# Finishing all token tiles under the last two experts, with the tokens of these two stored over them

### Which function is being tuned?

```python
def reference(...):
    ...
        h = h + gt1 * rms_norm(mix, g_post_mix[l])

        hn = rms_norm(h, g_pre_ffn[l]) * (1.0 + sc2) + sh2
        y = hierarchical_moe(hn, ...)
        h = h + gt2 * rms_norm(y, g_post_ffn[l])
    return h

def hierarchical_moe(h, ...):
    ...
    def expert_block(args):
        xblk, e = args
        return (jax.nn.silu(xblk @ w_gate_e[e]) * (xblk @ w_up_e[e])) @ w_down_e[e]

    yb = lax.map(expert_block, (xb, block_e))
    y = jax.ops.segment_sum(yb.reshape(P, D).astype(f32) * row_w[:, None], row_tok,
                            num_segments=N + 1)[:N]
    return y.reshape(Bsz, S, D).astype(h.dtype)
```

### Which lines change?

The share rows in DRAM get one place for each token and share (`y_d` has 2 x 1024 rows). An expert's result is now scattered there by GpSimd, an indirect DMA through a second table `idyt`, in which empty slots hold a number out of bounds that is skipped; the gathers of the experts' inputs skip empty slots too. Before that, `y_d` is filled with finite rows (`x`) during the mixer. The residual is also stored to `h_d`, and the weights of the shares to `w_d`. The shares of all tiles are loaded by plain DMA once the results of experts 0 to 29 have landed; their sums, norms and output additions are issued on VectorE and ScalarE among the last steps of experts 30 and 31. The tokens of these two experts are finished apart, in slot order (`ly`): own share from PSUM or `yy`, other share gathered from `y_d`, residual from `h_d`. They are scattered over the output after all tiles are stored. In the last expert's step, `silu` and `a_prod` move behind the last two weight pieces, and the table products on TensorE are split into more and smaller ones.

```diff
-        hb = at("hb", [P, 2, D], F32, o + 10)
-        Y1 = at("Y1", [P, NT, D], F32, o + 42)
-        Y2 = at("Y2", [P, NT, D], F32, o + 74)
-        yo = at("yo", [P, NT, D], F32, o + 106)
-        ysq = at("ysq", [P, D], F32, o + 138)
+        Yt = at("Yt", [P, NT, 2, D], F32, o + 10)
+        hb = at("hb", [P, 2, D], F32, o + 106)
+        ly = at("ly", [P, 2, D], F32, o + 114)
+        hs = [at("hs0", [P, D], F32, o + 162), at("hs1", [P, D], F32, o + 122)]
+        ysq = at("ysq", [P, D], F32, o + 154)
...
-        y_d = dram("y_d", (NCOL * BLK, D))
+        y_d = dram("y_d", (2 * S, D))
+        h_d = dram("h_d", (S, D))
+        w_d = dram("w_d", (2 * S, 2))
...
+        LATE = (E - 2, E - 1)
+        LANDED = [32 if t < N_ADD else 48 for t in range(NT)]
...
+                for y_half in (y_d[0:S], y_d[S:2 * S]):
+                    sp.dma_start(y_half[bass.ts(t, P), :], xrows[bass.ts(t, P), :]).then_inc(Z["s_xr1"], 16)
...
+                sp.dma_start(h_d[t * P:(t + 1) * P, :], hh[:, t % 2]).then_inc(Z[f"s_hst{t % 2}"], 16)
...
+            def both_shares(t):
+
+                for k in range(2):
+                    sp.dma_start(Yt[:, t, k], y_d[k * S + t * P:k * S + (t + 1) * P, :]).then_inc(s_Y[t], 16)
+
+            sp.wait_ge(Z["s_yst"], 16 * LATE[0])
+            for t in range(NT):
+                if t % 2 == 0 and t < 6:
+                    sp.wait_ge(Z["s_plo"], n - 2 + t // 2)
+                if t == 6:
+                    sp.wait_ge(Z["s_pc"], n - 4)
+                both_shares(t)
+                if t >= N_ADD:
+                    sp.dma_start(hb[:, t - N_ADD], h_d[t * P:(t + 1) * P, :]).then_inc(s_Y[t], 16)
+
             for t in range(N_ADD, NT):
-                residual(t, 0)
+                sp.wait_ge(Z["s_fin"], t + 1)
+                sp.dma_start(outv[t], Yt[:, t, 0]).then_inc(Z["s_hst0"], 16)
+            sp.wait_ge(Z["s_hst0"], 128 + 16 * (NT - N_ADD))
+            sp.wait_ge(s_out, 16 * (N_ADD + 2))
...
-                act.wait_ge(Z["s_ycp"], e + 1)
-                act.dma_start(y_d[row, :], yy[0:BLK, :]).then_inc(Z["s_yst"], 16)
...
-                else:
-                    silu(e, b, 6 * E - 4)
                 h(6)
                 h(7)
+                if last_x:
+                    silu(e, b, 6 * E - 4)
...
+            square(0, 0)
+            square(1, 1)
             a_high(E - 1, 1)
-            y_store(E - 2, bass.ts(E - 2, BLK), 6 * E - 2)
-            y_store(E - 1, bass.ts(E - 1, BLK), 6 * E)
+            y_out(E - 2, 6 * E - 2)
+            root(0, 2)
+            square(2, 2)
+            act.wait_ge(Z["s_ycp"], E - 1)
+            act.wait_ge(Z["s_wd"], 48)
+            do(ly[:, 0], yy[:], ACT.Copy, scale=lw[:, 0, 0:1]).then_inc(Z["s_ly"], 1)
+            square(3, 3)
+            root(2, 4)
+            act.wait_ge(Z["s_pc"], 6 * E)
+            do(ly[:, 1, 0:HALF], A[6][:, :], ACT.Copy, scale=lw[:, 1, 0:1])
+            do(ly[:, 1, HALF:D], A[7][:, :], ACT.Copy, scale=lw[:, 1, 0:1]).then_inc(Z["s_ly"], 1)
+            for t0 in (4, 6):
+                square(t0, t0)
+                square(t0 + 1, t0 + 1)
+                root(t0, t0 + 2)
+            for k in range(2):
+                act.wait_ge(Z["s_ysq"], NT + k)
+                act.wait_ge(Z["s_ysum"], NT + k + 1)
+                do(ysq[:], ly[:, k], ACT.Square, accum_out=lss[:, k:k + 1]).then_inc(Z["s_ysq"], 1)
+            act.wait_ge(Z["s_ysq"], NT + 2)
+            do(lsd[:], lss[:], ACT.Sqrt, scale=1.0 / D, bias=eps).then_inc(Z["s_ysd"], 1)
...
+                        for a in range(2):
+                            last = mm(A[0][:, 0:E], Aoh[:, k, t, :], Mtok[:, k, t, a],
+                                      t == 0 and k == 0 and a == 0, t == NT - 1 and k == 1 and a == 1, skip_group_check=True)
...
+                last = mm(A[3][:, 0:E], Aoh[:, 1, t, :], M12[:, 1, t], t == 0, t == NT - 1)
+            last.then_inc(Z["s_slots"], 1)
...
+            own.link(V.tensor_scalar(c32[:, 0], A[0][:, 0:E], 0.0, float(4 * S), ALU.is_equal, ALU.mult))
+            V.scalar_tensor_tensor(idxt[:, 0:E], A[0][:, 0:E], -1.0, c32[:, 0], ALU.add, ALU.add).then_inc(Z["s_tabd"], 1)
+            dve.wait_ge(Z["s_tabd"], 1)
+            dve.wait_ge(Z["s_slots"], 2)
+            own.link(V.scalar_tensor_tensor(idyt[:, 0:E], A[3][:, 0:E], float(S), idxt[:, 0:E], ALU.mult, ALU.add))
...
-            def destinations():
...
+            weights()
...
-                else:
-                    a_prod(e, b)
                 l_(6)
                 l_(7)
+                if last_x:
+                    a_prod(e, b)
...
+            def shares(t, landed):
+                dve.wait_ge(s_Y[t], landed)
+                V.scalar_tensor_tensor(Yt[:, t, 0], Yt[:, t, 1], wts[:, 1, t:t + 1], Yt[:, t, 0], ALU.mult, ALU.add).then_inc(Z["s_ysum"], 1)
...
+            def late_sum(k):
+                dve.wait_ge(Z["s_ly"], k + 1)
+                dve.wait_ge(Z["s_oth"], 16 * (k + 1))
+                V.scalar_tensor_tensor(ly[:, k], xg[:, k], lw[:, k, 1:2], ly[:, k], ALU.mult, ALU.add).then_inc(Z["s_ysum"], 1)
+
+            def late_row(k):
+                own.link(V.scalar_tensor_tensor(ly[:, k], ly[:, k], lrs[:, k:k + 1], rows[:, 3], ALU.mult, ALU.mult))
+                dve.wait_ge(Z["s_wd"], 80)
+                V.tensor_tensor(ly[:, k], ly[:, k], hs[k][:], ALU.add).then_inc(Z["s_fin"], 1)
+
+            for t in range(3):
+                shares(t, LANDED[t])
             a_low(E - 1, 1)
-            destinations()
+            shares(3, LANDED[3])
+            for t0 in (0, 2, 4):
+                roots(own, t0, t0 + 2, t0 // 2 + 1)
+                for t in (t0, t0 + 1):
+                    scaled(t).then_inc(Z["s_fin"], 1)
+                if t0 < 4:
+                    shares(t0 + 4, LANDED[t0 + 4])
+                    shares(t0 + 5, LANDED[t0 + 5])
+            dve.wait_ge(Z["s_wd"], 48)
+            late_sum(0)
+            late_sum(1)
+            roots(own, 6, 8, 4)
+            for t in (6, 7):
+                whole(t)
+            inverse(own, lss, lsd, lrs, lms, NT + 2, NT // 2 + 1)
+            own.link(V.tensor_tensor(lrs, lrs, lms, ALU.mult))
+            for k in range(2):
+                late_row(k)
...
+            def scatter(e, col):
+
+                pool.wait_ge(Z["s_ycp"], e + 1)
+                PL.tensor_copy(idyc[:], idyt[:, col]).then_inc(Z["s_idy"], 1)
+                pool.wait_ge(Z["s_idy"], e + 1)
+                settle(pool)
+                PL.indirect_dma_start(out=y_d[:, :], out_offset=bass.IndirectOffsetOnAxis(ap=idyc[:], axis=0), in_=yy[:], in_offset=None,
+                                      bounds_check=2 * S - 1, oob_is_err=False).then_inc(Z["s_yst"], 16)
...
+            for e in range(2, 5):
+                pool.wait_ge(Z["s_xTp"], 2 * e - 2)
+                gather(e, bass.ds(e, 1), e % 2)
+            pool.wait_ge(Z["s_L"], NT + 1)
+            PL.dma_start(w_d.rearrange("(a p) c -> p a c", p=P), wpair[:].rearrange("p k t c -> p (k t) c")).then_inc(Z["s_wd"], 16)
+            pool.wait_ge(Z["s_tabd"], 2)
+            with pool.Fori(0, (E - 6) // 2) as i:
...
+                    scatter(i * 2 + b, bass.ds(i * 2 + b, 1))
+                    e = i * 2 + (5 + b)
+                    pool.wait_ge(Z["s_xTp"], 4 * i + (2 * b + 8))
+                    gather(e, bass.ds(e, 1), 1 - b)
+            scatter(E - 6, bass.ds(E - 6, 1))
+            pool.wait_ge(Z["s_xTp"], 2 * E - 4)
+            gather(E - 1, bass.ds(E - 1, 1), 1)
+            pool.wait_ge(Z["s_wd"], 16)
+            for k, e in enumerate(LATE):
+                PL.indirect_dma_start(out=lw[:, k], out_offset=None, in_=w_d[:, :],
+                                      in_offset=bass.IndirectOffsetOnAxis(ap=idyt[:, e:e + 1], axis=0),
+                                      bounds_check=2 * S - 1, oob_is_err=False).then_inc(Z["s_wd"], 16)
+            for e in range(E - 5, LATE[0]):
+                scatter(e, bass.ds(e, 1))
+
+            def old_rows(k):
+                PL.indirect_dma_start(out=hs[k][:], out_offset=None, in_=h_d[:, :],
+                                      in_offset=bass.IndirectOffsetOnAxis(ap=idxt[:, LATE[k]:LATE[k] + 1], axis=0),
+                                      bounds_check=S - 1, oob_is_err=False).then_inc(Z["s_wd"], 16)
+
+            def other_shares(k):
+
+                pool.wait_ge(Z["s_yst"], 16 * LATE[k])
+                PL.indirect_dma_start(out=xg[:, k], out_offset=None, in_=y_d[:, :],
+                                      in_offset=bass.IndirectOffsetOnAxis(ap=ido[:, k:k + 1], axis=0),
+                                      bounds_check=2 * S - 1, oob_is_err=False).then_inc(Z["s_oth"], 16)
+
+            pool.wait_ge(Z["s_wd"], 48)
+            old_rows(0)
+            other_shares(0)
+            pool.wait_ge(Z["s_pc"], 6 * E - 2)
+            old_rows(1)
+            for t in range(NT):
+                pool.wait_ge(s_Y[t], LANDED[t])
```

(148 more changed lines are left out.)

71 lines of the change are left out of this document (41 added, 30 removed).

### What does the profiler show before the change?

The page is one execution under the profiler, slowest core; times in us unless marked ns, Lnnn a source line. Parts: engine busy times, 40 slices in busy tenths (PEclk is TensorE's granted clock), DMA queues, the critical chain, the costliest instruction groups (busy, mean ns, idle before and its releaser), DMA issues.

```text
span 1423.6 us, 19448 instructions
## 1 busy us (share of the span) xinstructions
PE 1323.8 (93%) x6491; PEld 1101.4 (77%) x6491; DVE 988.0 (69%) x1266; ACT 780.5 (55%) x924; POOL 237.8 (17%) x157
## 2 busy tenths in 40 slices
PE   5899999989999998999999799999999999999950
PEld 5777786878888887787887588888888888888840
DVE  5687780035655665446658798888888888888957
ACT  4621134244444443534323487778888887777833
POOL 0022222111111110343000111111111111112014
PEclk9999999999999999999999899999999999999985
DMA  9446322222222223554354799999999999999959
GB/s 376 172 148 222 119 52 70 93 70 74 71 66 66 66 66 125 186 212 152 119 192 175 249 354 409 410 410 410 410 410 410 410 410 410 410 410 410 410 190 293
DMA packets 196036, 346.03 MB, mean 243 GB/s; under 512 B 12359, under 2 KB 62599, under 8 KB 195997
## 3 DMA queue, kind: packets, MB, share of 16 engines
q1 hardware_dynamic: 179840, 287.25, 54.5%
q0 software_dynamic: 7776, 28.32, 5.7%
q10 hardware_dynamic: 8380, 29.97, 5.2%
HBM read 303.54 MB, written 41.96 MB: 243 GB/s over the span
## 4 chain that ended last, share of the span: by engine, by line
PE 88%; DVE 6%; ACT 3%; DMA 1%; issue 1%; POOL 0%; SPq 0%; ACTq 0%; DVEq 0%
PE bank L882 83%; PE bank L1215 2%; PE bank L1240 1%; DVE el L1857 1%; DMA adab<-in_w_ada_dram 1%; ACT gt L498 1%; DVE yo L1949 1%; DVE acc L1358 1%; DMA Y<-y_d,dest 0%; PE bank L1127 0%; DVE ov L1542 0%; PE bank L894 0%; DVE yo L1932 0%; DVE hnl L1437 0%; POOL Y L2056 0%
## 5 line engine op out<-in xcount | busy, mean ns | idle before, releaser
L1857 DVE TENSOR_TENSOR el<-raw,eh 128x2048 fp32r<-128x2048 f32 x192 | 432.3, 2285 | 50.9 <-ACT eh L498 50.6
L498 ACT ACTIVATE eh<-raw 128x2048 fp32r<-128x2048 f32 x192 | 361.6, 1913 | 52.0 <-DMA raw<-in_w_exp_up_dram 40.6
L882 PE MATMUL bank<-hnh,wh 128*128 128x512 f32 x576 | 231.6, 402 | 5.0 <-DVE hnl L1437 4.5
L882 PE MATMUL bank<-hnh,wl 128*128 128x512 f32 x576 | 228.9, 397 | 0.0
L882 PE MATMUL bank<-hnl,wh 128*128 128x512 f32 x576 | 228.0, 396 | 0.0
L882 PE MATMUL bank<-eh,xTh 128*128 128x512 f32 x512 | 206.5, 403 | 1.4 <-DVE xTl L1861 1.4
L882 PE MATMUL bank<-el,xTh 128*128 128x512 f32 x512 | 200.4, 391 | 0.0
L1984 POOL TENSOR_TENSOR wl<-raw,wh 128x1024 fp32r<-128x1024 f32 x41 | 102.8, 2508 | 481.8 <-ACT wh L498 481.8
L882 PE MATMUL bank<-eh,xTl 128*128 128x512 f32 x512 | 159.1, 392 | 0.0
L882 PEld LDWEIGHTS bank<-hnh,wh 128*128 128x128 f32 x576 | 109.1, 189 | 33.9 <-issue 10.5
L882 PEld LDWEIGHTS bank<-hnh,wl 128*128 128x128 f32 x576 | 109.0, 189 | 21.4
(11 more groups left out here) (285 smaller groups left out, 2065.5 us busy)
## 6 DMA issues: line engine op xcount, KB each, us to landing
raw<-in_w_exp_gate_dram SPq DMA_DIRECT2D x64, 1024.0 KB, 12.6
raw<-in_w_exp_up_dram SPq DMA_DIRECT2D x64, 1024.0 KB, 13.1
raw<-in_w_exp_down_dram SPq DMA_DIRECT2D x64, 1024.0 KB, 11.9
adab<-in_w_ada_dram SPq DMA_DIRECT2D x24, 1024.0 KB, 7.3
y_d<-yy ACTq DMA_DIRECT2D x32, 512.0 KB, 6.0
raw<-in_w_in_dram SPq DMA_DIRECT2D x40, 256.0 KB, 6.0
spill<-gt ACTq DMA_DIRECT2D x20, 512.0 KB, 2.6
raw<-in_w_gate_dram SPq DMA_DIRECT2D x32, 256.0 KB, 4.9
```

The lines of the kernel that those rows point to most:

```text
L498: return nc.scalar.activation(out_, in_, f, **kw)
L882: return nc.tensor.matmul(dst, l, r, start=start, stop=stop, **kw)
L1857: V.tensor_tensor(el[:, slot], raw6[slot], eh[:, HOME[slot]].bitcast(F32), ALU.subtract).then_inc(Z["s_plo"], 1)
```

### How fast was the old version?

| | us |
|---|---|
| time before, median of 3 runs (lowest to highest) | 1427.47 (1425.73 to 1427.80) |
| the profiled execution's own time | 1425.32 |
| its span | 1423.6 |
| TensorE busy | 1323.8 (93%) |
| VectorE busy | 988.0 (69%) |
| ScalarE busy | 780.5 (55%) |
| GpSimd busy | 237.8 (17%) |
| mean granted TensorE clock | 0.972 of full speed |

### What was predicted before the run?

TensorE was taken to bound the experts, DMA and GpSimd the tail. The sum was 1427.5 - 2.5 (tail) + 1 (work ahead of the experts) = 1426 us, 8 times in 10 between 1418 and 1434.

### Did it help?

Run time went up by 0.55%.

The changed kernel took 1435.04 us (median of 5 runs, 1433.35 to 1436.35); the kernel before, in the same comparison, 1427.04 us (1425.73 to 1427.80). The ratio is 1.0055, with a 95% interval of 1.0041 to 1.0070: 8 us slower.

What follows compares the result with a forecast made beforehand.

Steps and rivals of the forecast that it cites:

- The end: Whole kernel: 1426 us, from a tail ending at 1421 against 1423.6, a gain of 2.5 us, and 1 us lost ahead.
- drain of the stores: Tail: six accumulating stores, 3.1 MB at 210 GB/s, 15 us behind 1396, together with tiles 6 and 7 until about 1411.
- The loads of all shares: Tail: 8 MB of shares and 1 MB of residual start about 1360 and at about 400 GB/s end near 1385.
- Expert 30's scatter and the gather of the other shares: Tail, behind all loads: index copy 1.3 us, issue and landing 5, to 1391; expert 31's other share 4 to 6, to 1396.
- The two final scatters: Tail, behind the stores: two scatters into the output, one after the other, 4 us each, to 1419.
- The 2 us to close the kernel: End of the span: 2 us behind the final scatters, from 1419 to 1421.
- The product put back by 3 us: Last down product: VectorE's three sums ahead of the last low part delay it some 3 us, not on the new path.
- TensorE as the bound through the experts: Expert loop: TensorE bounds it, so smaller traffic and GpSimd's second index copy of 1.3 us bring and cost nothing.
- The 1 us put down for the work ahead of the experts: Ahead of the experts: more table products, new weights on VectorE and eight more stores cost an estimated 1 us.
- The rival named: Tail: late loads, or indirect scatters of 8 us instead of 4, three in series: 1434 us; slower by over 0.2%: chance 0.24.

### Why the prediction missed

**The main cause.** The tokens of experts 30 and 31 are stored over the output by two scatters, one after the other, behind every other store. Nothing else is left to run meanwhile: the DMA engines' share is 0.11 in the last 15 us. Without these two scatters the kernel took 1426.1 us, 0.9993 of the time before (0.9984 to 1.0003); with them 1435.0, 1.0055 (1.0041 to 1.0070). The two scatters cost 9 us, and the rest of the change brings nothing that can be measured: its loads start 17 us sooner, but the stores ahead of the scatters have landed only at 1420.2.

**The end, 1426 forecast, 1435.0 measured, range 1418 to 1434.** The direction was wrong: a small gain in the tail was forecast, and the tail is 8.3 us longer. The forecast followed the right row of DMAs, link by link. The tail was forecast to end at 1421 and ended at 1433.0: 2 us of these 12 had come by the first store (1398 instead of 1396), 8 came in the drain of the stores, and 2 behind it. So the mechanism was named, and the sizes of its links were wrong: the loads, the drain and the close came out too long.

**The loads of all shares, forecast to end near 1385, ended at 1391.0.** They were to start at 1360 and move 9 MB at 400 GB/s. They were issued from 1361.8, when expert 29's scatter had landed 6.3 us after its issue; the DMA engines were full only from 1364; two further gathers ran among them; and all of it moved at 385 GB/s.

**Expert 30's scatter and the gather of the other shares, forecast 11 us, took 9.5** (from 1391.0 until VectorE adds these shares at 1400.5). The stores did not wait for that sum: they were issued right behind the gather's issue, 7 us behind the last load. This link was slightly too long in the forecast, and it began 6 us late.

**The drain of the stores, forecast to end at 1411, held the next link until 1421.1.** This is the step that failed most. It was put at 3.1 MB over 210 GB/s, 15 us from 1396, and the 1 MB of tiles 6 and 7 was named but not added. All 4.2 MB at 210 GB/s are 20 us, from 1398 to 1418 (212 GB/s over that stretch), and 3 us more pass until GpSimd issues the first final scatter. The rate itself was right, and it belongs to the accumulation: with six plain stores in place of the accumulating ones they moved at about 412 GB/s, the final scatters began at 1413.7, and the kernel took 1428.3 us. This rate alone is not what sets the changed kernel apart, since the kernel before accumulates the same six tiles at 210 GB/s; what differs is that two more scatters now wait for the stores. The Trainium skill, "DMA: Bandwidth & Descriptors", "Rules for kernel authors", says that an accumulate reads its destination and writes it later. The halved rate at a full busy share agrees with that, though no run shows the read itself.

**The two final scatters, forecast 4 us each, took 4.2 and 2.7** (issues at 1421.1 and 1425.3, the second landed at 1428.0). The 4 us were an estimate for which the profile before has no scatter, and they were nearly right. The 2 us to close the kernel behind them were 5.0, and what fills these was not looked into. The Trainium skill, "DMA: Bandwidth & Descriptors", "Anatomy of one DMA — SWDGE (gpsimd) path", gives a DMA issued from GpSimd a fixed cost of about 2 us beside its bytes. The measured 3.3 and 2.7 us from issue to landing agree with that.

**The product put back by 3 us was put back by 10** (end 1385.4 against 1375.2), since VectorE's three sums and ScalarE's two squares ahead of it wait for loads. That it is off the path was right: with the low part, the high part and the copy of expert 30's result ahead of the squares and sums, the product waited 1.7 us instead of 8.8, and the kernel took 1436.2 us.

**TensorE as the bound through the experts: right.** The activation Silu follows the gate and up products of each expert. From the first to the last Silu it is 1361.9 - 816.2 = 545.7 us before and 1363.0 - 817.3 = 545.7 after, with 31 scatters from GpSimd in place of plain stores. The eight other profiles with the change have 545.7 to 549.3 against this one profile of the kernel before, so a cost of a microsecond or two is not excluded. The 1 us put down for the work ahead of the experts was 1.1 in this pair of profiles; over all profiles with the change the first Silu starts between 816.0 and 818.2, so the term is no larger than the scatter of the runs.

**The rival named, loads that start late or scatters of 8 us each, at 1434 us, came true by half.** The loads did start late, at 1361.8 instead of 1360, and were at full rate only at 1364. The scatters did not take 8 us: from issue to landing it was 3.2 for expert 30's and 3.3 and 2.7 for the final two. That the time is near the rival's is in the main the drain of the stores, which the rival did not name.

**Where the head start went.** The loads run some 17 us sooner than the gathers did. The first 9 us of that go while the DMA engines have little to do but expert 30's scatter and the gather behind it. Issuing the stores of tiles 0 to 3 ahead of that, among the loads, does not help (1435.3 us): the last load then lands 23.4 us after its issue instead of 15.0, and VectorE's row behind the gather takes the end. Leaving out the scatter of expert 30 altogether, and with it the wait for all loads, does not help either (1435.9 us, last load 26.0 us after its issue). Finishing tiles 6 and 7 on VectorE ahead of the sums for experts 30 and 31 does nothing by itself (1435.4); both moves together gave 1433.2, whose interval (1.0029 to 1.0063) overlaps that of the changed kernel. So two rows run side by side behind the last load, the accumulating stores to 1421 and VectorE's last rows to 1414, and in the three runs that moved stores out of the first and among the loads, on full DMA engines, the last load took 8 to 11 us longer to land. How the time would be with neither the final scatters nor the handoff was not tried.

### What carries over to other kernels?

When work is moved ahead under another stage, look at what must then be added behind it: two scatters in series behind the last store cost more than loads started 17 us earlier had left to give. Count the moved work in busy time of the resource it uses, here the DMA engines, and mark each stretch in which that resource waits for a landing; a head start is worth only what these stretches leave. Before trusting an experiment that frees something, check in its trace that it was freed: a run that moved only the last low and high parts forward left the product waiting 7.1 us, for another copy.

### What did the runs show of the hardware?

Accumulating stores into DRAM moved half of what plain ones did at the same full busy share: about 210 GB/s against 412 for 512 KB stores of the same tiles. Beside them the total fell too: 400 GB/s for loads and two gathers, 263 for all with four accumulating stores among the loads.

The scatter of expert 29 took GpSimd 2.7 us to issue and 6.3 us until it had landed; that of expert 30, with the DMA engines otherwise idle, 1.0 and 3.2 us. That of expert 28 was issued in 1.0 as well. Why expert 29's is slower was not tried.
